# A hybrid decoder step with expert lookup: sample scores, idle matmuls, transposes and late loads rearranged

**Trace summary.** How to read it: one execution, slowest core, us unless ns; L and a number is a source line. 1 busy time by engine, 2 the same in 40 slices (tenths; PEclk the granted TensorE clock), 3 DMA queues, 4 the chain that set the end, 5 groups by cost and what they waited for, 6 DMA issues and landing times.

```text
span 1020.0 us, 21636 instructions
## 1 busy us (share of the span) xinstructions
PE 1008.5 (99%) x6665; PEld 895.9 (88%) x6665; DVE 819.3 (80%) x1819; ACT 546.2 (54%) x1036; POOL 373.4 (37%) x291
## 2 busy tenths in 40 slices
PE   9999999999999999999999999999999999999997
PEld 7997747999999999998888999988888888888876
DVE  5344377777889988879997599988888889999888
ACT  5436476454545444445556555555555555555553
POOL 0244500000078888888887885011111111111000
PEclk9999999999999999999999999999999999999999
DMA  8656889344588899999899856778889899888763
GB/s 293 257 214 230 306 274 318 121 156 133 189 213 227 227 312 325 308 333 280 270 281 288 231 134 187 256 230 288 302 307 311 299 320 327 301 308 302 260 218 127
DMA packets 123857, 261.77 MB, mean 257 GB/s; under 512 B 29168, under 2 KB 70144, under 8 KB 122496
## 3 DMA queue, kind: packets, MB, share of 16 engines
q1 hardware_dynamic: 89280, 198.31, 56.8%
q0 software_dynamic: 34240, 62.30, 22.2%
q10 hardware_dynamic: 288, 0.59, 0.2%
HBM read 236.83 MB, written 26.38 MB: 258 GB/s over the span
## 4 chain that ended last, share of the span: by engine, by line
PE 92%; SPq 3%; DVE 2%; DMA 1%; ACT 1%; issue 0%; DVEq 0%; ACTq 0%
PE ps L640 12%; PE ps L641 12%; PE ps L642 12%; PE ps L1154 11%; PE ps L1156 11%; PE ps L1155 11%; PE ps L1098 7%; PE ps L1100 4%; SPq L449 3%; PE ps L1131 3%; PE ps L728 2%; DVE w_lo L1590 1%; PE ps L1024 1%; DMA ring<-in_w_out_dram 1%; DMA ring<-in_w_in_dram 0%; PE ps L1044 0%
## 5 line engine op out<-in xcount | busy, mean ns | idle before, releaser
L1590 DVE TENSOR_TENSOR w_lo<-ring,w_hi 128x512 fp32r<-128x512 f32 (+1 forms) x440 | 386.5, 883 | 113.3 <-ACT w_hi L1211 95.5
L1211 ACT CAST w_hi<-ring 128x512 fp32r<-128x512 f32 (+1 forms) x437 | 338.1, 774 | 76.4 <-PE ps L1156 53.1
L577 POOL DMA_INDIRECT gates<-spread_out,spread_at x128 | 241.6, 1888 | 129.4 <-DVE spread_out L2043 82.4
L640 PE MATMUL ps<-h_both,w_hi 128*128 128x256 f32 (+1 forms) x808 | 234.2, 290 | 0.3 <-issue 0.3
L641 PE MATMUL ps<-h_both,w_hi 128*128 128x256 f32 (+1 forms) x808 | 230.2, 285 | 0.0
L642 PE MATMUL ps<-h_both,w_lo 128*128 128x256 f32 (+1 forms) x808 | 228.9, 283 | 0.0
L1154 PE MATMUL ps<-w_hi,y_hi 128*128 128x512 f32 x496 | 193.2, 390 | 0.0
L1155 PE MATMUL ps<-w_hi,y_lo 128*128 128x512 f32 x496 | 193.0, 389 | 0.0
L1156 PE MATMUL ps<-w_lo,y_hi 128*128 128x512 f32 x496 | 193.0, 389 | 0.0
L640 PEld LDWEIGHTS ps<-h_both,w_hi 128*128 128x128 f32 x808 | 153.6, 190 | 1.3 <-issue 1.3
L641 PEld LDWEIGHTS ps<-h_both,w_hi 128*128 128x128 f32 x808 | 153.1, 190 | 0.0
(11 more groups left out here) (393 smaller groups left out, 1489.3 us busy)
## 6 DMA issues: line engine op xcount, KB each, us to landing
ring<-in_uT_dram SPq DMA_DIRECT2D x128, 512.0 KB, 4.5
ring<-in_v_dram SPq DMA_DIRECT2D x128, 512.0 KB, 4.6
activations<-u_out SPq DMA_DIRECT2D x96, 128.0 KB
a_in<-activations SPq DMA_DIRECT2D x96, 128.0 KB, 4.3
ring<-in_w_in_dram SPq DMA_DIRECT2D x21, 512.0 KB, 5.0
gates<-spread_out SPq DMA_DIRECT2D x8, 1024.0 KB, 9.1
ring<-in_w_q_dram SPq DMA_DIRECT2D x16, 512.0 KB, 3.3
ks<-in_cache_sb_dram POOLq DMA_DIRECT2D x16, 256.0 KB, 3.2
```

What stands on the lines that cost most here:

```text
L577: nc.gpsimd.indirect_dma_start(g_dram, bass.IndirectOffsetOnAxis(ap=spread_at[:, m:m + 1], axis=0), spread_out[:, m:m + 1], None, compute_ ...
L640: mm(out, hi, hi_, start=start, stop=False)
L1211: nc.scalar.copy(w_hi[slot][:, x], ring[:, ring_slot, x]).then_inc(part_hi, 2 if half is None else 1)
L1590: V.tensor_tensor(w_lo[slot][:, x], ring[:, ring_slot, x], w_hi[slot][:, x].bitcast(F32), ALU.subtract).then_inc(part_lo[ring_slot], 2 if ...
```

**Old kernel.**

| what | value |
|---|---|
| median of 3 runs | 1021.34 us (1021.18 to 1021.76) |
| profiled execution, its own time | 1021.76 us |
| its span | 1020.0 us |
| TensorE matmuls busy | 1008.5 us (99%) |
| VectorE busy | 819.3 us (80%) |
| ScalarE busy | 546.2 us (54%) |
| GpSimd busy | 373.4 us (37%) |
| mean DMA rate | 257 GB/s |
| input projection, attention, output projection and norm | 0 to 211 us |
| query scores | 211 to 279 us |
| experts up | to 660 us |
| experts down | 664 to 1013 us |

**Computes.**

```python
z = x @ w_in                               # q, k, v of both mixers, branch gates
# mixer A, stick-breaking: w[i,j] = exp(logsigmoid(s[i,j]) - sum over k between j and i of softplus(s[i,k]))
# mixer B: gates * (compressed, selected, window attention), ALiBi on each
m = concat(rms(o_A) * g_A, rms(o_B) * g_B) @ w_out
h = layer_norm(ALPHA * x + m, ln1_g, ln1_b)
def peer_chunk(h, w_q, sub_keys, u_tab, v_tab):
    q = (h @ w_q).reshape(C, PEER_HEADS, 2, D_KEY // 2)
    s = jnp.einsum('cphd,phkd->cphk', q, sub_keys).astype(jnp.float32)
    s1, i1 = lax.top_k(s[:, :, 0], PEER_TOPK)
    s2, i2 = lax.top_k(s[:, :, 1], PEER_TOPK)
    ...
    g = jax.nn.softmax(top_s, axis=-1)
    a = jax.nn.gelu(jnp.einsum('cpkd,cd->cpk', u_tab[e], h)).astype(jnp.float32)
    return jnp.einsum('cpk,cpkd->cd', (g * a).astype(v_tab.dtype), v_tab[e])
y = layer_norm(ALPHA * h + peer(h), ln2_g, ln2_b)
```

**Modification.** On TensorE: 9 instead of 13 idle matmuls at the start; the transposes of the sample scores come after the selected-branch scores, and those of the new tokens go to other banks (3 and 4); the sample tokens are picked before the step `u == 5` turns its probabilities; eight transposes of `h4` become matmuls with the identity. On ScalarE the copy of the compressed keys comes ahead of the exponent and logarithm of the sample scores, and the sample exponents come after the prompt's. On VectorE the softplus sum of the samples (`ss_plus`) comes after the first prompt maxima, and the argument of the samples after the second prompt scaling; row dots come two tiles earlier. On the DMA queues the late gates come in four loads instead of eight, and the first four `a_in` tiles are loaded in the common loop.

```diff
--- before.py
+++ after.py
@@ -499,16 +499,13 @@
                             sp.wait_ge(y_l, 4 * i + r - 3)
                             sp.dma_start(a_in[:, r, :], tile(a_dram, i, r)).then_inc(a_full[r], 16)
 
-            values_in(1, 3, False)
+            values_in(1, AFTER // 4 + 1, False)
+            sp.wait_ge(y_mul, AFTER)
+            sp.dma_start(ln2[:, :, :], ln2_rows).then_inc(ln2_in, 16)
+            values_in(AFTER // 4 + 1, KEPT // 4, False)
             for r in range(2):
                 sp.wait_ge(spill[r], 16 * (NE - KEPT) // 2)
-            for r in range(4):
-                sp.dma_start(a_in[:, r, :], a_dram[KEPT + r]).then_inc(a_full[r], 16)
-            values_in(3, AFTER // 4 + 1, False)
-            sp.wait_ge(y_mul, AFTER)
-            sp.dma_start(ln2[:, :, :], ln2_rows).then_inc(ln2_in, 16)
-            values_in(AFTER // 4 + 1, KEPT // 4 + 1, False)
-            values_in(KEPT // 4 + 1, NE // 4)
+            values_in(KEPT // 4, NE // 4)
 
             sp.wait_ge(z_out, 1)
             sp.dma_start(y_out[TP:T, :], zsam[:, :]).then_inc(out_y, 16)
@@ -607,22 +604,20 @@
             gates_out(sent, 128)
             pool.wait_ge(spread_in, 16 * 8 * TOPK)
             pool.wait_ge(w_mm, 2 * (AT_U + U_ALONE))
-            for q in range(4):
+            def gates_back(q):
                 if q:
                     pool.wait_ge(gates_in, 16 * q)
-                pool.dma_start(gates[:, 1, 16 * q:16 * (q + 1), :], g_rows[:, 16 * q:16 * (q + 1), :]).then_inc(gates_in, 16)
-
-            def late_gates(h, m):
-                pool.wait_ge(vg_in[m % 2], 16 * (m // 2 + 1))
-                pool.wait_ge(y_l, 4 * (h + 1))
-                pool.wait_ge(gates_in, 64 + 16 * h)
-                j = NE // 2 + 8 * h
-                pool.dma_start(gates[:, 0, 8 * h:8 * (h + 1), :], g_rows[:, j:j + 8, :]).then_inc(gates_in, 16)
+                part, j = (1, 16 * q) if q < 4 else (0, 16 * q - NE // 2)
+                pool.dma_start(gates[:, part, j:j + 16, :], g_rows[:, 16 * q:16 * (q + 1), :]).then_inc(gates_in, 16)
+
+            for q in range(4):
+                gates_back(q)
             pool.wait_ge(g_sb, 4 + GN // 4)
             for m in range(2, SLOTS):
                 row_in(m, m, m - 1)
-                if m in range(4, 20, 2):
-                    late_gates(m // 2 - 2, m)
+                if m in (4, 6, 8, 10):
+                    pool.wait_ge(y_l, 4 * (m - 2))
+                    gates_back(2 + m // 2)
 
         @block.tensor
         def _(pe):
@@ -660,7 +655,7 @@
 
 
             pe.wait_ge(zero_done, 1)
-            for _ in range(13):
+            for _ in range(9):
                 mm(ps[:, 7, :], idle_bits[:, 0:64].bitcast(BF16), idle_bits[:, :].bitcast(BF16), start=True, stop=True)
 
             x_parts, o_parts, h_parts = (x_hi, x_lo), (o_hi, o_lo), (h_hi, h_lo)
@@ -775,14 +770,6 @@
             ins.then_inc(ss_qk, 1)
             sb_values(2)
             sb_values(3)
-            pe.wait_ge(ss_row, 1)
-            for p in range(2):
-                for w in range(2):
-                    nc.tensor.transpose(ps[:, 2, p * 256 + w * 128:p * 256 + (w + 1) * 128],
-                                        zrow[:, w, p * 128:(p + 1) * 128], ident)
-            for w in range(2):
-                ins = nc.tensor.transpose(ps[0:32, 1, w * 128:(w + 1) * 128], zrow[:, w, PAST:PAST + 32], ident)
-            ins.then_inc(ss_t, 1)
 
             def ns_scores(br, keys_of):
                 for b in range(NB):
@@ -798,8 +785,15 @@
             for w in range(2):
                 mm(ps[:, 3, 320 + w * 24:344 + w * 24], k("selrow", 32)[:, w * 128:(w + 1) * 128], gnat[0:32, 2, :],
                    start=True, stop=True)
+            pe.wait_ge(ss_row, 1)
+            for p in range(2):
+                for w in range(2):
+                    nc.tensor.transpose(ps[:, 2, p * 256 + w * 128:p * 256 + (w + 1) * 128],
+                                        zrow[:, w, p * 128:(p + 1) * 128], ident)
+            for w in range(2):
+                ins = nc.tensor.transpose(ps[0:32, 3 + w, 384:512], zrow[:, w, PAST:PAST + 32], ident)
+            ins.then_inc(ss_t, 1)
             pe.wait_ge(win_in, 16)
-            pe.wait_ge(ss_new, 1)
             ns_scores(1, lambda b: winkv[:, b, 0:PAST])
 
             hd = hdn[:, :, :].rearrange("p j (s g n) -> p j s g n", g=2, n=NC_)
@@ -955,6 +949,8 @@
             for u in range(9):
                 if u + 2 < 8:
                     np_scores(u + 2)
+                if u == 5:
+                    ss_tokens()
                 if u == 7:
                     ns_turn()
                 if u < 8:
@@ -963,8 +959,6 @@
                     ns_values()
                 if u >= 1:
                     np_values(u - 1)
-                if u == 5:
-                    ss_tokens()
                 if u == 7:
                     rms_sums(0)
                 if u == 1:
@@ -1078,8 +1072,7 @@
             pe.wait_ge(h4_ready, 1)
             pe.wait_ge(s_sb, 4 + 14)
             for c in range(KD):
-                ins = nc.tensor.transpose(ps[:, 4 + c // 4, c % 4 * 128:(c % 4 + 1) * 128],
-                                          h4[:, c, :, :].rearrange("p a b -> p (a b)"), ident)
+                ins = mm(ps[:, 4 + c // 4, c % 4 * 128:(c % 4 + 1) * 128], h4[:, c, :, :], ident, start=True, stop=True)
             ins.then_inc(hr_mm, 1)
 
 
@@ -1293,6 +1286,8 @@
             act.wait_ge(ss_t, 1)
             nc.scalar.copy(zss[:, 0:512], ps[:, 2, :])
             A(lss[:, 0:512], ps[:, 2, :], ACT.Abs)
+            act.wait_ge(ckv_mm, 1)
+            nc.scalar.copy(ckT[:, :, :], ps[:, 5, 0:NSEQ * NC_].rearrange("p (s n) -> p s n", n=NC_)).then_inc(ckv_sb, 1)
             act.wait_ge(ss_new, 1)
             link(A(lss[0:32, 512:768], zss[0:32, 512:768], ACT.Abs))
             parts = ((slice(0, 128), slice(0, 512)), (slice(0, 32), slice(512, 768)))
@@ -1302,8 +1297,6 @@
             for rows, c in parts:
                 ins = A(lss[rows, c], lss[rows, c], ACT.Ln, bias=1.0)
             ins.then_inc(ss_ln, 1)
-            act.wait_ge(ckv_mm, 1)
-            nc.scalar.copy(ckT[:, :, :], ps[:, 5, 0:NSEQ * NC_].rearrange("p (s n) -> p s n", n=NC_)).then_inc(ckv_sb, 1)
             act.wait_ge(ckv_mm, 2)
             act.wait_ge(cmp_clear, 1)
             for g in range(2):
@@ -1366,13 +1359,13 @@
                     nc.scalar.copy(ptns[:, :, :], ps[0:32, 0, :].rearrange("p (a b) -> p a b", b=256))
                     nc.scalar.copy(ptcs[:, :], ps[0:NC_, 1, 0:256]).then_inc(ns_pt, 1)
                 np_copy(u)
-                if u == 0:
-                    ss_exp()
                 if u == 7:
                     act.wait_ge(rm_mm, 1)
                     deviation(srow[:, :], ps[:, 7, 0:T], 512).then_inc(rm_sd, 1)
                 if u + 2 < 8:
                     np_exp(u + 2)
+                if u == 0:
+                    ss_exp()
                 if u in (2, 3):
                     ns_exp(u - 2)
                 if u == 3:
@@ -1608,7 +1601,7 @@
             dots, dots_from = [0], []
 
             def dot_at(j):
-                return 3 * j + 2 if j < LIST_DOTS else 3 * LIST_DOTS + 2.1 * (j - LIST_DOTS)
+                return 3 * j if j < LIST_DOTS else 3 * LIST_DOTS + 2.1 * (j - LIST_DOTS)
 
             def row_dot():
                 j = dots[0]
@@ -1697,12 +1690,8 @@
             sb_out(2)
             sb_out(3)
             dve.wait_ge(ss_t, 1)
-            V.tensor_tensor(zss[0:32, 512:768], ps[0:32, 1, 0:256], k("blockn", 32), ALU.add).then_inc(ss_new, 1)
-
-            dve.wait_ge(ss_ln, 1)
-            V.scalar_tensor_tensor(lss[:, 0:512], zss[:, 0:512], 0.0, lss[:, 0:512], ALU.max, ALU.add)
-            V.scalar_tensor_tensor(lss[0:32, 512:768], zss[0:32, 512:768], 0.0, lss[0:32, 512:768],
-                                   ALU.max, ALU.add).then_inc(ss_sp, 1)
+            V.tensor_tensor(zss[0:32, 512:768].rearrange("p (w c) -> p w c", w=2), ps[0:32, 3:5, 384:512],
+                            k("blockn", 32).rearrange("p (w c) -> p w c", w=2), ALU.add).then_inc(ss_new, 1)
 
             dve.wait_ge(ns_qk, 1)
             dve.wait_ge(out_kv, 32)
@@ -1730,6 +1719,12 @@
                 V.tensor_reduce(grow[:, :, :], gtmp[:, :, :].rearrange("p w (h b) -> p w b h", b=3), AX, ALU.add)
                 V.tensor_reduce(sm[:, 68:70], ssc[:, :, :], AX, ALU.max, negate=True).then_inc(ns_s, 1)
 
+            def ss_plus():
+                dve.wait_ge(ss_ln, 1)
+                V.scalar_tensor_tensor(lss[:, 0:512], zss[:, 0:512], 0.0, lss[:, 0:512], ALU.max, ALU.add)
+                V.scalar_tensor_tensor(lss[0:32, 512:768], zss[0:32, 512:768], 0.0, lss[0:32, 512:768],
+                                       ALU.max, ALU.add).then_inc(ss_sp, 1)
+
             def nc_scale():
                 dve.wait_ge(nc_e, 1)
                 cm = k("cmask").rearrange("p (w n) -> p w n", n=NC_).unsqueeze(1).to_broadcast([128, 4, 2, NC_])
@@ -1796,6 +1791,7 @@
```

(9 more changed lines are left out.)

**After the run.** Run time went up by 0.61%.

The changed kernel took 1027.47 us (median of 7 runs, 1024.94 to 1031.39) against 1021.5 us before: a ratio of 1.0061, with a 95% interval of 1.0043 to 1.008, or 6.2 us more (4.4 to 8.2). The profiled execution took 1030.56 us with a span of 1028.8 us, 8.8 us over the span of the profiled execution before.

A forecast was written before the change was run, and what follows sets the result against it. TensorE was taken to bound the kernel, streaming almost without pause. 1021.3 us + 0.9 (transposes as float32 matmuls) + 1.1 (sample scores) = 1023.3 us, range 1021.4 to 1025.2.

The forecast's parts named there:

- the two parts that it summed: On TensorE: eight transposes turned into float32 matmuls, +0.9 us, and the later sample scores, +1.1 us.
- the parts that it counted as zero: Row dots, gate loads and activation loads: they act only in the expert stages, where TensorE never waits, so zero.
- the row dots counted as zero: Expert stages: TensorE never waits there, so row dots two tiles earlier on VectorE change nothing, zero us.
- The idle matmuls: Start: four fewer gain nothing; a gap may postpone the higher clock, about 1.5 us, one chance in four, not summed.
- The sample order: Sample scores: later softplus sum delays suffix sums about 1.3 us, and through stores the output-weight load; +1.1 us together.
- Transposes turned into float32 matmuls: On TensorE: eight transposes of 0.11 us each become float32 matmuls of 0.22 us each, adding 0.9 us.
- Gate and activation loads: Expert stages: relieving or shifting the DMA there gives nothing because TensorE never waits; counted as zero.

**Why the prediction was wrong.**

The kernel became 6.2 us slower (4.4 to 8.2), where about 2 us were forecast, with no more than 3.9 us in the range. The direction was right, the size was not: the two parts that it summed held roughly, and the parts that it counted as zero did not cost nothing.

**The step that failed: the row dots counted as zero.** The prediction held that the dots act only in the expert stages, where TensorE never waited, and so cost nothing. This was false, and it is the main cause of the miss and the largest single part of the loss. With the dots two tiles earlier and nothing else changed the kernel took 1026.18 us, a ratio of 1.0035 (1.002 to 1.005), 3.6 us. TensorE did not wait there before, but VectorE did: 1.2 us for the first gathered row. GpSimd asks for the rows only behind 32 scatters that build the gate array, at 353.05 us with the dots early and 353.38 us before, so an earlier dot cannot find its row earlier; the first dot waited 2.39 us for it and the second, 4.7 us behind, 1.23 us. The low parts of the weights (what is left of a weight after rounding, without which TensorE cannot go on) stand behind the dots in VectorE's program, and TensorE waited 0.58 and 1.35 us for them. Experts up grew from 307.3 to 309.7 us. When, with the dots just as early, the rows were asked for ahead of two of those scatters, the stage took 307.3 us again and the whole ratio was 1.0009 (0.9993 to 1.0026). With everything changed except the dots it took 308.2 us, without a wait for rows. Experts up accounts for 2.4 of the 3.6 us. Another 1.5 us lay in experts down, from the first gate matmul to the sum over sample rows: 388.9 us where the three kernels that touched neither dots nor loads took 387.3 to 387.4 us. With the rows asked for earlier it was still 388.2 us. Whether the early dots cause that part is open.

**The idle matmuls: the mechanism was named, and left out of the sum.** The prediction gave one chance in four to 1.5 us lost at the lower clock. The traces show it in all three kernels with nine idle matmuls: after the idle matmuls TensorE paused 1.4 to 2.0 us for `x_lo`, the low part of the input that VectorE makes, and its real matmuls then started 0.24 us apart (1.2 GHz) instead of 0.13, up to 10.4, 11.0 and 12.9 us. The first matmul of the compression, behind the input projection, came at 84.9 to 85.9 us, against 83.3 to 83.8 us in the five kernels with thirteen. The time with only this changed, 1.0003 (0.9989 to 1.0016), allows at most 1.6 us of it, so how much is left over many executions is not settled. The clock of all the timed executions points the same way: its mean was 0.9962 to 0.9969 of full in the three kernels with nine idle matmuls and 0.9974 to 0.9982 in those with thirteen. Among 31 executions of the kernel before, one with a mean clock 0.001 lower took about 0.8 us longer, so the lower clock of the changed kernel (0.9962 against 0.9977) is worth about 1.2 of the 6.2 us, an estimate that holds every fall of the clock, not the start alone. The Trainium skill ("TensorE: Matmul & The Clock Gate", "What's actually happening") says that the lower rate is the default and that activity lifts it; by that, removing activity before the real work delays the higher clock, and the spacing in these traces agrees.

**The sample order: the mechanism was right, the size only roughly tested.** The change was forecast to start the suffix sums 1.3 us later, and through them the load of output weights that TensorE waited for, for 1.1 us in all. With only the sample order changed, TensorE had three new waits of 2.3 us together, its old wait of 1.8 us shrank to 0.4, the suffix sums started 1.8 us later and the awaited weights were taken up 1.4 us later, and the stretch from the compression to the sums of the layer norm grew by 1.1 us. That this is the forecast to the tenth is luck: with the old order the same stretch took 115.3 to 116.7 us at full clock, against 117.8 us. The time, 1.0009 (0.9994 to 1.0023), allows any loss up to 2.4 us.

**Transposes turned into float32 matmuls: right.** Eight transposes of 0.11 us were to become float32 matmuls of 0.22 us, 0.9 us more. Each became two instructions, and experts up, in the kernel with everything but the dots changed, took 308.2 us instead of 307.3. This part was not timed alone.

**Gate and activation loads: counted as zero too, and the traces speak against it.** With the loads alone changed the time was 1.0007 (0.9988 to 1.0025), which settles nothing. But in all three traces with the new loads VectorE waited for one activation tile at the same place in experts down, 1.9, 2.7 and 3.2 us, and the stretch from the first gate matmul to the sum over sample rows took 388.2, 389.0 and 389.4 us instead of 387.3 to 387.4. Behind the two longer waits TensorE waited 0.8 and 1.3 us for the low part of the activations.

The timed parts and the 0.9 us of the transposes, 3.6 + 0.3 + 0.9 + 0.7 + 0.9 = 6.4 us, lie near the 6.2 us of the whole, but the intervals of the small parts are wide, about 1.5 us either way, and taken from the medians of the same batches the sum is 7.8 us. The other way round, the kernel with everything but the dots changed measured 1.0037 (1.0022 to 1.0052), 3.8 us, where the prediction had 2.0 us for the same parts. By these figures 2.4 of the 4.2 us that it missed are the dots, as much as experts up shows in the trace, and 1.8 us are left for the idle matmuls and the loads, which it had also put at nothing. How those 1.8 us divide is open.

**What to carry to other kernels.**

An engine that never waits today says nothing about how much the engines feeding it can slip. Before moving a step earlier on a feeding engine, look whether that step already waits for a transfer: if it does, moving it only lengthens the wait, and what stands behind it in program order comes later. Asking for the rows earlier took the loss of experts up away here and gained nothing beyond that (1.0009, 0.9993 to 1.0026).

Short, separate waits of a feeding engine were absorbed here up to 2.5 us each; two waits, of 2.4 and 1.2 us with 4.7 us between the dots they preceded, were not.

**What the runs showed of the hardware that was not expected.**

The granted clock in the profile's rows can miss a slow stretch at the start: it says 1.00 at 9 to 12 us for the kernel with only the idle matmuls changed, whose matmuls of 288 columns start 0.24 us apart there, as up to 10.98 us in the changed kernel, where it says 0.66. The spacing of equal matmuls is the better witness.

In the profiled execution of the whole change the granted clock was 0.66 in the stretch 160 to 165 us, with matmuls of unchanged shape, in a stage of many transposes and small matmuls. It stayed at 1.00 there with only the sample order changed and with everything but the dots changed; what brought it down there was not found. Two other kernels fell later in the same stage: with only the idle matmuls changed the granted clock was 0.57 from 180 to 184 us, and with the dots and the row requests both earlier 0.53 from 176 to 183 us. Around these two falls TensorE stood idle 2.2 and 2.7 us in one wait; with the same wait at 0.2, 1.1 and 1.8 us the clock stayed at 1.00. That the wait brings the fall about is not shown. The falls cost about 1.7 and at most 3.3 us, an estimate from the rows, and are the larger part of the spread of that stage, 115.3 to 119.8 us, among kernels with the same code there.

The wait for the output weights was 0.2, 1.1, 1.8, 2.2 and 2.7 us in five executions whose attention code is the same. Those weights arrive behind eight stores of 1 MB, and a change that acts through such a load cannot be judged by one trace.
